# Own places for the normalised token tiles ahead of the projections

## What was changed

Five places `xns`, one for each token tile, are laid behind the memory's tiles and three tables that are in use early. In `normalise` VectorE no longer waits for `filled` before a norm, all norms of the call come first, and all low parts follow. TensorE's transposes of the first token norm read `xns`; later norms use `xn` as before.

```diff
     mv_sb = r.put("mv_sb", [P, MT, D])
+    r.at += 3 * TILES * 32 * 4
+    xns = r.put("xns", [P, TILES, D])
+    assert r.at <= nc.sbuf_usable_end
...
                 for k in range(4):
-                    src = xn[0:rows[i], (first + i) % 2, (half * 4 + k) * P:(half * 4 + k + 1) * P]
+                    src = (xns[0:rows[i], i] if first == MT else xn[0:rows[i], (first + i) % 2])[:, (half * 4 + k) * P:
+                                                                                                 (half * 4 + k + 1) * P]
...
             ve.wait_ge(gain_in, 16 * (n + 1))
+            if n == 1:
+                skip(N_CK * 4 + N_CV * MT)
             for i in range(n_tiles):
-                if first + i >= 2:
-
-                    b, value = xn_groups[first + i - 2]
-                    ve.wait_ge(filled[b], value)
+
                 rows = ROWS[i]
-                ve.scalar_tensor_tensor(xn[0:rows, (first + i) % 2, :], src[0:rows, i, :], sm["rstd"][0:rows, i:i + 1],
+                out = xn[0:rows, i] if n == 0 else xns[0:rows, i]
+                ve.scalar_tensor_tensor(out, src[0:rows, i, :], sm["rstd"][0:rows, i:i + 1],
                                         gain[0:rows, :], ALU.mult, ALU.mult).then_inc(xn_ready, 1)
-                if n == 1 and i == 0:
-                    skip(N_CK * 4 + N_CV * MT)
                 take = [turns.take(), turns.take()]
                 xn_groups.append(take[1])
                 todo.append((first + i, i, take))
-                if i >= 1:
-                    low_parts(*todo.pop(0))
-            low_parts(*todo.pop(0))
+            while todo:
+                low_parts(*todo.pop(0))
```

## The computation

```python
def rmsnorm(x, g, eps=RMS_EPS):
    xf = x.astype(jnp.float32)
    y = xf * lax.rsqrt(jnp.mean(xf * xf, axis=-1, keepdims=True) + eps)
    return (y * g.astype(jnp.float32)).astype(x.dtype)

def memory_kv(mem, g_mem, w_ck, w_cv):
    b, m, _ = mem.shape
    mn = rmsnorm(mem, g_mem)
    return (mn @ w_ck).reshape(b, m, CA_HEADS, CA_DH), (mn @ w_cv).reshape(b, m, CA_HEADS, CA_DH)

def layer(...):
    n = rmsnorm(x, g_mix)
    z = n @ w_in
    q, k, v, rx, rg, gates = jnp.split(z, SPLIT_AT, axis=-1)
    ...   # rotary, differential attention, RG-LRU, w_out, cross-attention, PEER
```

## Where the time went without the edit

| what | value |
|---|---|
| device time, median of 3 runs | 2469.58 us (2468.88 to 2477.94) |
| profiled execution: its own time | 2465.09 us |
| profiled execution: span | 2463.3 us |
| mean granted TensorE clock | 0.941 of full speed |
| TensorE busy | 2297.0 us (93% of the span) |
| VectorE busy | 1544.5 us (63%) |
| GpSimd busy | 1166.9 us (47%) |
| from 76.0 to 99.5 us: TensorE, VectorE, GpSimd busy | 5.74, 22.71, 15.55 us |

### Its profile

The page is one execution under the profiler, slowest core; times in us unless marked ns, Lnnn a source line. Parts: engine busy times, 40 slices in busy tenths (PEclk is TensorE's granted clock), DMA queues, the critical chain, the costliest instruction groups (busy, mean ns, idle before and its releaser), DMA issues.

```text
span 2463.3 us, 29790 instructions
## 1 busy us (share of the span) xinstructions
PE 2297.0 (93%) x11005; PEld 1757.1 (71%) x11005; DVE 1544.5 (63%) x2697; ACT 666.8 (27%) x1421; POOL 1166.9 (47%) x744
## 2 busy tenths in 40 slices
PE   6699999979979999998998999999889999999996
PEld 6699987755547887998998999999634444444442
DVE  2366763444463133499999999999555555555555
ACT  2144431133341132133343544444200000100001
POOL 8455554420002424416665677777444444544451
PEclk9799999955589999999999999999999999999998
DMA  6322324211022313126554999999899999999994
GB/s 243 115 91 98 105 100 140 79 60 35 17 65 85 146 35 111 57 83 230 176 177 145 326 352 368 365 363 359 314 360 384 378 377 383 386 379 381 385 377 167
DMA packets 220195, 541.96 MB, mean 220 GB/s; under 512 B 20129, under 2 KB 119266, under 8 KB 211106
## 3 DMA queue, kind: packets, MB, share of 16 engines
q1 hardware_dynamic: 113024, 243.30, 28.9%
q0 software_dynamic: 55424, 201.42, 21.6%
q10 hardware_dynamic: 51618, 95.52, 10.7%
HBM read 472.18 MB, written 67.67 MB: 219 GB/s over the span
## 4 chain that ended last, share of the span: by engine, by line
PE 56%; DVE 31%; issue 5%; DMA 3%; ACT 2%; SPq 2%; POOL 1%; ACTq 0%; POOLq 0%; DVEq 0%
PE ps L971 24%; PE ps L598 17%; DVE ring_u L1902 5%; PE ps L715 5%; DVE ps L1911 3%; PE ps L748 3%; DVE hot L2058 2%; DVE hot L2056 2%; DMA ge<-ge_scratch 2%; PE ps L577 2%; PE ps L798 2%; PE ps L752 1%; SPq L447 1%; DVE pickp L1982 1%; DVE chosen L1986 1%
## 5 line engine op out<-in xcount | busy, mean ns | idle before, releaser
L971 PE MATMUL ps<-vraw,gf 128*128 128x512 f32 x1536 | 664.7, 595 | 21.6 <-DVE gf L2072 11.7
L971 PEld LDWEIGHTS ps<-vraw,gf 128*128 128x128 f32 x1536 | 292.9, 191 | 392.9 <-issue 372.4
L507 POOL DMA_INDIRECT ring_u<-u_rows,place_of x192 | 235.9, 1229 | 411.6 <-DVE ring_u L1902 391.8
L488 POOL TENSOR_SCALAR wH<-raw 128x1024 fp32r<-128x1024 f32 x112 | 120.6, 1095 | 646.5 <-PE ps L598 493.3
L498 POOL TENSOR_TENSOR uL<-uraw,uH 128x1024 fp32r<-128x1024 f32 x128 | 323.4, 2539 | 116.0 <-ACT uH L1411 114.9
L923 PE MATMUL ps<-actH,uH 128*128 128x384 f32 x1024 | 347.5, 339 | 7.7 <-POOL uL L498 6.9
L923 PE MATMUL ps<-actH,uL 128*128 128x384 f32 x1024 | 343.0, 335 | 0.0
L923 PE MATMUL ps<-actL,uH 128*128 128x384 f32 x1024 | 343.0, 335 | 0.0
L1902 DVE SCALAR_TENSOR_TENSOR ring_u<-ring_u,xn 128x1024 f32<-128x1024 f32 x192 | 312.8, 1629 | 0.0
L598 PE MATMUL ps<-actH,wH 128*128 128x288 f32 (+1 forms) x960 | 287.3, 299 | 7.0 <-DVE actL L1572 7.0
L598 PE MATMUL ps<-actH,wL 128*128 128x288 f32 (+1 forms) x960 | 285.2, 297 | 0.0
(11 more groups left out here) (291 smaller groups left out, 3427.8 us busy)
## 6 DMA issues: line engine op xcount, KB each, us to landing
uraw<-wu SPq DMA_DIRECT2D x128, 512.0 KB, 4.5
vraw<-wv SPq DMA_DIRECT2D x128, 512.0 KB, 7.4
raw<-wts SPq DMA_DIRECT2D x56, 1024.0 KB, 4.9
ge_scratch<-ge ACTq DMA_DIRECT2D x128, 192.0 KB, 4.6
c_scratch<-cst ACTq DMA_DIRECT2D x12, 2048.0 KB, 9.9
cg<-c_scratch SPq DMA_DIRECT2D x32, 768.0 KB, 13.2
ge<-ge_scratch SPq DMA_DIRECT2D x128, 192.0 KB, 8.2
xres<-x ACTq DMA_DIRECT2D x2, 2048.0 KB, 12.1
```

Source lines behind the costliest of these rows:

```text
L488: pool.tensor_scalar(hi[:, cut], w[:, cut], 1.0, 1.0, ALU.mult, ALU.mult).then_inc(high_done, 1)
L507: pool.indirect_dma_start(out=ring_u[:, s % RING, :], out_offset=None, in_=a["u_rows"], in_offset=bass.IndirectOffsetOnAxis(ap=place_of[:, ...
L971: mm = pe.matmul(bank(2 * i + half), gf[:, q % GF_RING, i * P:(i + 1) * P], vraw[:, q % V_RING, half * CHUNK:(half + 1) * CHUNK], start=q ...
```

## Expected

The prediction took TensorE to be waiting for VectorE where the change acts. 17 us less on the path minus 3 us paid back gives 14 us net, so 2456 us, with a range of 2451 to 2469 us.

## Timing with the edit

Faster: a run takes 0.69% less time than it did.

| | before | after |
|---|---|---|
| device time, median | 2471.21 us (4 runs, 2468.88 to 2477.94) | 2453.94 us (4 runs, 2453.18 to 2454.51) |
| ratio of the times, 95% interval | | 0.9931 (0.9916 to 0.9945) |
| profiled execution: time, span | 2465.09, 2463.3 us | 2453.18, 2451.4 us |
| first rg matmul, in the trace | 99.51 us | 83.49 us |

The kernel is faster by 0.69%, some 17 us (by the interval, 14 to 21 us). The rg projection starts 16.0 us earlier.

The account below looks back on a forecast made before the run.

Parts of the forecast that it names:

- That the norm was blocked by GpSimd: Third token tile's norm in VectorE: its 14.68 us come from GpSimd's run, which ends 1.1 us before it does.
- 17 us less between the first and the last low part: VectorE behind the memory projections: with three norms moved earlier, low parts end near 82.5 instead of 99.45 us.
- 3 us paid back in full: Three moved norms delay GpSimd's weight pieces by about 1.0 us each; TensorE, already waiting at 64.89 us, feels all 3 us.
- A plain shift behind it: Behind the rg projection's start at 99.51 us TensorE is busy without a break, so the rest should merely shift.
- The way to the other side: Third norm, arriving at 35.5 us, is shut out until 91.5 us; low parts end near 101 us: 2471 us, 1.5 us slower.

## Looking back

### Why the prediction was right, and what it mis-sized

**The main cause.** Before the change one norm, the third token tile's, stood 14.68 us in VectorE, 13.5 us of it kept out by GpSimd, which split weights without a pause from before its arrival at 77.95 us to 91.55 us. TensorE waited behind it. Taking GpSimd's work out of that stretch, and changing nothing else in the old kernel, cut the norm to 3.05 us: the recurrent projection started at 86.60 instead of 99.51 us, and the kernel took 2456.03 us against 2472.47 us. The change reaches a little more by moving three norms: start at 83.49 us, 2453.94 us.

**That the norm was blocked by GpSimd: right.** Five places with the old order left it at 14.67 us and the time the same (ratio 0.9995, 0.9985 to 1.0004), so neither the two places nor the wait for one was the cost. All norms first, but late, cost 20.73 us for three and the time stayed (ratio 1.0007, 0.9997 to 1.0016), so the order of norms and low parts was not the cost either. The prediction compared the long norm with four others of its shape; of the other token tiles' norms three have that shape, as the fifth has 64 rows. The reading holds: the norm right behind the long one, with GpSimd idle, took 1.27 us.

```profile
93.75 1.27 DVE L1555 SCALAR_TENSOR_TENSOR xn<-xres,small,gain 128x1024 f32<-128x1024 f32 x1
```

The Trainium skill, page "SBUF — State Buffer", section "Who interferes with whom", says that a VectorE instruction with two inputs in SBUF contends with a GpSimd instruction that reads SBUF, and that one with at most one SBUF input does not, outside VectorE's 2-port modes. The traces agree: the norm reads the tokens and the gain from SBUF and was kept out; the low parts, which read one input from PSUM, ran ten in 5.53 us beside GpSimd's work.

**17 us less between the first and the last low part: right.** It was 17.2 us (22.7 us before, 5.5 us after). With the long norm freed alone, in the old kernel, the same stretch took 11.1 us, so 11.6 us of the 17.2 us are the block. The other 5.6 us are what the three norms still took in that stretch there (3.05, 1.27 and 1.26 us) and the change takes out of it.

**3 us paid back in full: the step that was mis-sized.** The forecast took 1.0 us from GpSimd for each moved norm and let TensorE feel all of it, for a net gain of 14 us. GpSimd did lose 2.9 us and TensorE's next weight piece came 2.76 us later (67.65 instead of 64.89 us). But the token transposes started only 1.16 us later: the 36 matmuls up to there took 8.47 us instead of 10.07 us. In the profiled run of before, TensorE had the granted clock at 0.54 for the first 3.7 us of them; in the changed kernel at 1.00. The sum was therefore 17.2 - 1.2 = 16.0 us, not 14. That the change brought the better clock is not shown, and two runs speak against it. The old kernel with GpSimd's work taken out of the later stretch waited 2.18 us at that place, and the changed kernel with three norms put back to the old time 2.23 us, as long as before (2.23 us); both still did these matmuls in 8.47 and 8.48 us. At equal clock the gain would be an estimated 17.2 - 2.8 = 14.4 us, so the further 1.6 us is luck as far as these runs show. The device times, 14 to 21 us apart by their interval, cannot tell 14.4 from 16.0 us.

**A plain shift behind it: right in this pair of traces, for a reason that holds only in part.** The lead was 16.0 us at the matmuls that began at 318.1 us before, and 15.7 us at the start of the last stage (1748.8 instead of 1764.5 us). The reason given was that TensorE is busy without a break. From 160 to 330 us it was busy for all 170 us, but from 330 to 700 us for 344 of 370 us, so it does wait again there. And the lead need not last in every trace: the old kernel with GpSimd's work taken out led by 12.5 us at the first of these two places (305.6 us) and by 8.4 us at the second (1756.1 us). Why is open.

**The way to the other side: did not come about.** The fear was that the third norm, moved to 35.3 us and again arriving inside a subtraction, would be shut out until 91.5 us. It waited 2.3 us for that one subtraction and went in, though GpSimd made no pause of over 0.1 us from 30.95 to 94.52 us. Held to the old time, in the changed order, it met what was feared: the projection started at 100.42 us and the kernel took 2474.75 us. So the danger was real. Why the norm was let in at 37.7 us no run shows, and the prediction gave no reason for it: on this step it was right by luck.

### What to carry to other kernels

An instruction that takes ten times what its like takes elsewhere, with no idle time shown before it, is worth a look at the other engines: here its end, 1.1 us behind the end of GpSimd's run, pointed to the cause. Move a norm that reads two SBUF operands to a time at which nobody waits for it, or hold GpSimd's work back for as long as it takes; holding it back was one condition in the program and gained nearly as much (2456.03 us, against 2453.94 us with the norms moved). Price the other engine's loss as well, about 1.0 us for each norm here, and follow it to whoever waits for that engine.

### What the runs showed of the hardware that was not expected

A VectorE instruction can be passed over at many changes of GpSimd's instructions, not only at one. The Trainium skill, page "SBUF — State Buffer", section "Summary: rules for kernel authors", says that when a VectorE instruction with two SBUF inputs meets a GpSimd instruction that reads SBUF, the second to issue is blocked until the first finishes. Here the measurement differs: in the kernel before, the norm was still out after the subtraction that it met had ended, and eight more GpSimd instructions went by. It happened in three kernels, each time in the run that ended near 91.5 us: in the kernel before, in it with five places alone, and in the changed kernel with three norms put back (arrivals at 77.95, 77.74 and 74.19 us). In the changed kernel it happened to a small `tensor_scalar` on 128x8 elements, which stood 6.95 us from 87.61 us, until GpSimd's run ended at 94.52 us:

```profile
87.61 6.95 DVE L1583 TENSOR_SCALAR small<-lamp 128x8 f32<-128x8 f32 x1 [4.17 <-DMA small<-gsub]
```

Between 30 and 43 us of the changed kernel the five norms waited for one GpSimd instruction at most, though GpSimd ran the same pairs there. What decides between the two was not tried and stays open.

The granted clock behind a wait is not the same from run to run. At the same matmul, behind a wait of 2.2 us, it was 0.54 over the next 3.7 us in the kernel before and in it with five places alone (waits of 2.23 and 2.24 us). It was 1.00 in the old kernel with GpSimd's work taken out of the later stretch and in the changed kernel with three norms put back (2.18 and 2.23 us). So the length of this wait alone does not set it.
